# Seven block products in the input stage of a two-block transformer kernel

### What does this kernel compute?

```python
def rms_norm(x, g):
    xf = x.astype(jnp.float32)
    y = xf * lax.rsqrt(jnp.mean(xf * xf, axis=-1, keepdims=True) + EPS)
    return (y * g.astype(jnp.float32)).astype(x.dtype)
...
def first_block(x, mem, positions, ...):
    a0 = ATTN_WIDTH                       # 512; D_MODEL 1024, SEQ 512, float32
    ...
        h = rms_norm(x, g_pre_mix[l])
        proj = jnp.einsum('bsd,de->bse', h, w_in[l])

        q = proj[..., 0:a0].reshape(B, S, N_ATTN_HEADS, HEAD_DIM)
        k = proj[..., a0:2 * a0].reshape(B, S, N_ATTN_HEADS, HEAD_DIM)
        v = proj[..., 2 * a0:3 * a0].reshape(B, S, N_ATTN_HEADS, HEAD_DIM)
        q = apply_rope(q, positions)
        ...
        y_conv = short_gated_conv(b_gate, c_gate, u, conv_w[l])

        qx = proj[..., x0:x0 + XATTN_WIDTH]
        mem_kv = jnp.einsum('bmd,de->bme', rms_norm(mem, g_mem[l]), w_mem_kv[l])
        y_x = memory_cross_attention(qx, mem_kv)
        ...
        y = jnp.einsum('bse,ed->bsd', y, w_out[l])
        x = x + rms_norm(y, g_post_mix[l])

        h2 = rms_norm(x, g_pre_mlp[l])
        f = jnp.square(jax.nn.relu(jnp.einsum('bsd,df->bsf', h2, w_up[l])))
        f = jnp.einsum('bsf,fd->bsd', f, w_down[l])
        x = x + rms_norm(f, g_post_mlp[l])
    return x
...
def second_block(x, c, ctx, c_ctx, ...):
    # modulation, latent attention (mla), eight gated recurrent heads (hg),
    # w_out, then a mixture of 32 experts with 4 per token
    ...
def reference(...):
    x = first_block(x, mem, positions, ...)
    return second_block(x, c_2, ctx_2, ...)
```

### What was edited?

Of the input stage's six tiles the second query tile, both key tiles and the two value tiles (together, as two units of 512 columns by 256 tokens) become units of seven block products. VectorE sums the blocks of `h` once, GpSimd sums the weight blocks, ScalarE and VectorE combine. Both value tiles are read until the end of the stage. The eight rotary turns move with the values and now end behind the stage's last product. In the heads the order of tiles is changed, so that kept sums come later after their tile; four filler steps become six before each head's norm, with other slot counts; and the second rotary turn of the first latent group no longer waits for all of its stage.

```diff
@@ -137,10 +137,11 @@
         cols("w_q_b_2", 384 * g + 192, P, 6)
         cols("w_kv_b_2", 512 * g, 512, 2)
     for n in range(8):
-        for j, parts in enumerate(((C_HQ, C_ZF), (C_G, C_ZB), (C_V,), (C_P7, C_P8))):
-            out.append(("w_in_2", 0, DC, [(at + P * n, P) for at in parts], P * len(parts)))
-            if n and j >= 2:
-                out.extend([("sums", 0, DC, [], 2 * P)] * (4 - j if j == 2 else 1))
+        for parts in ((C_HQ, C_ZF), (C_V,), (C_G, C_ZB), None, None, (C_P7, C_P8), None):
+            if parts:
+                out.append(("w_in_2", 0, DC, [(at + P * n, P) for at in parts], P * len(parts)))
+            elif n:
+                out.append(("sums", 0, DC, [], 2 * P))
     for i in range(4):
         cols("w_out_2", 256 * i, 256)
     return out
@@ -150,7 +151,7 @@
 NT = len(WT)
 ROW_OF = {t: i for i, t in enumerate(t for t in range(NT) if WT[t][0] != "sums")}
 SUMS = [t for t in range(NT) if WT[t][0] == "sums"]
-SUMMED = [t - 1 if i % 3 == 2 else t - 3 for i, t in enumerate(SUMS)]
+SUMMED = [t - (3, 2, 1)[i % 3] for i, t in enumerate(SUMS)]
 HALF_TILE = SLOT // 2
 N_HALVES = 2 * len(SUMMED)
 STAGED = 3
...
@@ -232,13 +233,20 @@
         probs1, probsT1, masked = A.take(4 * T, 4), A.take(2 * T, 2), A.take(4 * T, 4)
         yconv = A.take(2 * T, 2)
         modrow = A.take(6 * 256)
+        by_block = lambda a: v3(a, 16)
+        side_cols = arena[:, DC * T + 2 * 4 * T + TT * 512:][:, 0:DC * T]
+        late_cols = arena[:, A.at - 6 * 256 - 6 * 1024:A.at - 6 * 256]
+        in_sums = by_block(side_cols)
+        in_weight_sums = [by_block(late_cols[:, 2048 * j:2048 * j + 2048]) for j in range(2)]
+        value_weight_sums = by_block(late_cols[:, 2048:6144])
+        in_first = [modrow[:, HALF * j:HALF * j + HALF] for j in range(2)]
+        in_two = [v3(modrow[:, 512 * j + 512:512 * j + 1024], 2) for j in range(2)]
         yatt = mem.rearrange("p a b -> p (a b)")
         yatt = v3(yatt[:, 0:4 * T], 4)
         yxa = v3(hm.rearrange("p a b -> p (a b)")[:, 0:2 * T], 2)
         A = Area(DC * TA)
         mix_out = A.take(DC * T, DC)
         ffn = [A.take(DC * T, DC) for _ in range(2)]
-        by_block = lambda a: v3(a, 16)
         down_sums, up_sums = by_block(A.take(DC * T)), by_block(A.take(DC * T))
         weight_sums = [v3(arena[:, DC * T:DC * TA], 16), A.take(16 * P, 16)]
         down_terms = [A.take(3 * HALF, 3) for _ in range(4)]
...
@@ -532,6 +540,9 @@
         stages = {}
         state = {"tile": 0}
 
+        def halves_of(dst):
+            return dst if isinstance(dst, tuple) else (dst[:, :, 0:HALF], dst[:, :, HALF:T])
+
         def next_tile(quick=False):
             t = state["tile"]
             state["tile"] += 2 if quick else 1
@@ -586,8 +597,18 @@
             seven.append(Seven(len(pairs), t, "head", None, None, ha, head_sums, both_of(to), sums_tile))
             pair(stage, [[([(t, None, None), (sums_tile, None, None)] * (7 * DC // 4), P, 0, HALF)]], [])
 
+        def in_quick(t, second, i, own, other):
+
+            seven_at[len(pairs)] = len(seven)
+            seven.append(Seven(len(pairs), t, "in", i, None, h, in_sums, (own, other), second))
+            used = [(t, None, None), (t if second is None else second, None, None)]
+            pair("in1", [[(used * (7 * DC // 4), P, 0, HALF)]], [])
+
         def weight_block(t, odd, m):
             return tile_ap(t)[:, odd:DC:2, P * m:P * m + P]
+
+        def value_sum(j):
+            return v3(value_weight_sums.rearrange("p a b -> p (a b)")[:, 1024 * j - 1024:1024 * j], 4)
 
         def token_block(src, half, odd):
             return src[:, odd:DC:2, HALF * half:HALF * half + HALF]
@@ -605,13 +626,15 @@
         plain = lambda w, k: w[:, k, :]
         for i in range(6):
             t = next_tile()
-            if i < 4:
-                to = q1 if i < 2 else k1
-                feature_pair("in1", [t], h, T, [to[:, 2 * (i % 2), :], to[:, 2 * (i % 2) + 1, :]])
-            else:
-                for j in (0, 2):
-                    token_pair("in1", t, h, [j, j + 1], plain, 256,
-                               [v1[:, j, 256 * (i - 4):256 * (i - 3)], v1[:, j + 1, 256 * (i - 4):256 * (i - 3)]])
+            to = q1 if i < 2 else k1
+            if i == 0:
+                feature_pair("in1", [t], h, T, [to[:, 0, :], to[:, 1, :]])
+            elif i < 4:
+                in_quick(t, None, i, to[:, 2 * (i % 2):2 * (i % 2) + 2, 0:HALF], to[:, 2 * (i % 2):2 * (i % 2) + 2, HALF:T])
+            elif i == 5:
+                for j in range(2):
+                    in_quick(t - 1, t, j, v3(v1[:, j, :], 2), v3(v1[:, j + 2, :], 2))
+        in_seven = len(seven)
         modv = v3(mod[:, :], 48)
 
         def modulation_set(i):
...
@@ -697,7 +720,7 @@
         mlp_seven = len(seven)
         for n in range(8):
             st, m = f"hg{n}", n % 2
-            ta, tb, tv = (next_tile() for _ in range(3))
+            ta, tv, tb = (next_tile() for _ in range(3))
             sa, sb = (next_tile() for _ in range(2)) if n else (None, None)
             tc = next_tile(quick=n)
 
@@ -763,17 +786,21 @@
                 n += 1
             return done, n
 
-        ROPE_STEPS = [4 * 2 * DC + 6 + 7 * r for r in range(8)]
+        wsum_count = [4 * (i + 1) - 4 * (i >= in_seven - 1) for i in range(mlp_seven)]
+        TILE_STEPS = 7 * DC // 2
+        VALUES_AT = 2 * DC + 3 * TILE_STEPS
+        ROPE_STEPS = [VALUES_AT + 6 + 7 * r for r in range(8)]
         SET = 4 * DC
         ONE_TILE = [5, 1, 5, 1, 3, 1]
         SIDE_SLOTS = ([SET, 0] + ONE_TILE + [SET, 0] + [8, 3, 8, 3, 7, 3] + [SET, 0] + [3, 1] * 4
                       + [SET, 0] + ONE_TILE + [SET, 0] + ONE_TILE + [SET, 0] + [0, 0] * 2)
         assert len(SIDE_SLOTS) == 48
         PAIR_SLOTS = [1] * 20
-        HEAD_SLOTS = [62, 7, 6, 4, 9] + [9, 9, 9, 8, 8, 8, 8] + [1]
+        HEAD_SLOTS = [62, 7, 6, 4, 9] + [9, 9, 9, 8, 8, 8, 7] + [2]
+        FIRST_HEAD_SLOTS = [67, 5, 5, 3, 8] + [9, 9, 9, 8, 8, 8, 7] + [2]
         MIX_FIRST, MIX_SECOND = range(4), range(4, DC)
         MIX_SLOTS = [16, 2, 1, 1, 4] + [2, 2, 3, 3, 3, 3, 3] + [1] + [1, 3, 8]
-        assert sum(HEAD_SLOTS) == 3 * 7 * DC // 2 + 8 * DC and sum(MIX_SLOTS) == DC * (DC - 1)
+        assert sum(FIRST_HEAD_SLOTS) == sum(HEAD_SLOTS) == 3 * 7 * DC // 2 + 8 * DC and sum(MIX_SLOTS) == DC * (DC - 1)
 
 
         NORMS = [("pre_mix", x, 8, T), ("mem", mem, 8, M), ("attn", yatt, 4, T), ("conv", yconv, 2, T),
...
@@ -1009,19 +1036,29 @@
             gp.dma_start(tokof.rearrange("(p n) o -> p (n o)", p=P),
                          zeros.bitcast(i32)[:, 0:N_ROWS // P]).then_inc(s_yclear, 16)
 
-            gp.wait_ge(s_modt, 1)
-            gp.wait_ge(s_norm, normed("xattn"))
-            for i, (_, t, *_) in enumerate(seven[:mlp_seven]):
+            for i, (_, t, *_, second) in enumerate(seven[:mlp_seven]):
+                if i == in_seven - 1:
+                    continue
+                if i == in_seven:
+                    gp.wait_ge(s_modt, 1)
+                    gp.wait_ge(s_norm, normed("xattn"))
                 w11, w12, w21, w22 = (weight_block(t, odd, m) for odd in range(2) for m in range(2))
                 t1, t2, t3, t4 = (weight_sums[i % 2][:, 4 * j:4 * j + 4, :] for j in range(4))
+                if i < in_seven:
+                    t1, t2, t3, t4 = (in_weight_sums[i % 2][:, 4 * j:4 * j + 4, :] for j in range(4))
                 gp.wait_ge(s_slot[t % RING], 16 * (t // RING + 1))
+                if second is not None:
+                    gp.wait_ge(s_slot[second % RING], 16 * (second // RING + 1))
+                    w11, w21 = (tile_ap(t)[:, odd:DC:2, :] for odd in range(2))
+                    w12, w22 = (tile_ap(second)[:, odd:DC:2, :] for odd in range(2))
+                    t1, t2, t3, t4 = (value_sum(j + 1) for j in range(4))
                 if i >= 2:
                     gp.wait_ge(s_pair, seven[i - 2].n + 1)
                 gp.tensor_tensor(t1, w12, w11, ALU.subtract).then_inc(s_wsum, 1)
                 gp.tensor_tensor(t3, w22, w12, ALU.subtract).then_inc(s_wsum, 1)
-                gp.wait_ge(s_wsum, 4 * i + 1)
+                gp.wait_ge(s_wsum, wsum_count[i] - 3)
                 gp.tensor_tensor(t2, w22, t1, ALU.subtract).then_inc(s_wsum, 1)
-                gp.wait_ge(s_wsum, 4 * i + 3)
+                gp.wait_ge(s_wsum, wsum_count[i] - 1)
                 gp.tensor_tensor(t4, w21, t2, ALU.subtract).then_inc(s_wsum, 1)
 
             gp.wait_ge(s_res, 1)
...
@@ -1272,18 +1309,30 @@
                     pe.wait_ge(s_slot[t % RING], 16 * (t // RING + 1))
                 pe.wait_ge(s_evac, n - 1)
 
+                values = part == "in" and sums_tile is not None
+                if values:
+                    blocks = [[tile_ap(tile)[:, odd:DC:2, :] for tile in (t, sums_tile)] for odd in range(2)]
+                    one = slice(P * seven[i].i, P * seven[i].i + P)
+                    w = lambda odd, m: blocks[odd][m]
```

(144 more changed lines are left out.)

### What does the profiler show before the change?

The page is one execution under the profiler, slowest core; times in us unless marked ns, Lnnn a source line. Parts: engine busy times, 40 slices in busy tenths (PEclk is TensorE's granted clock), DMA queues, the critical chain, the costliest instruction groups (busy, mean ns, idle before and its releaser), DMA issues.

```text
span 2848.5 us, 48895 instructions
## 1 busy us (share of the span) xinstructions
PE 2700.6 (95%) x20685; PEld 1703.3 (60%) x20685; DVE 1137.1 (40%) x2233; ACT 628.2 (22%) x1302; POOL 525.1 (18%) x555
## 2 busy tenths in 40 slices
PE   7998999999999999999999999998998989999996
PEld 3554788888765666888888864343433334333334
DVE  3444452334432331477777775221221122222225
ACT  0233110000112333444444453100010000000003
POOL 0000324444035562122222220000000000000002
PEclk9999999999999999999999999999999999999998
DMA  4345122222146562122222226999999999999996
GB/s 178 118 179 206 60 74 89 89 89 84 65 142 209 185 202 98 45 97 97 97 97 97 97 104 260 417 416 416 373 417 417 383 416 385 416 416 416 416 416 260
DMA packets 134459, 643.39 MB, mean 226 GB/s; under 512 B 17169, under 2 KB 32545, under 8 KB 84449
## 3 DMA queue, kind: packets, MB, share of 16 engines
q1 hardware_dynamic: 99440, 562.35, 49.4%
q0 software_dynamic: 18672, 66.89, 7.1%
q10 hardware_dynamic: 16128, 11.03, 1.2%
HBM read 598.23 MB, written 41.97 MB: 225 GB/s over the span
## 4 chain that ended last, share of the span: by engine, by line
PE 84%; DMA 8%; DVE 4%; issue 2%; ACT 1%; POOL 0%; ACTq 0%; SPq 0%; DVEq 0%; POOLq 0%
PE product_banks L1277 21%; PE product_banks L1163 19%; PE product_banks L1718 16%; PE product_banks L1725 9%; DMA space<-in_wgu 5%; PE score_banks L1598 2%; PE out_bank L1725 1%; PE out_bank L1444 1%; PE product_banks L1221 1%; DMA x<-in_wgu 1%; DMA space<-weight_sums_kept 1%; PE product_banks L1257 1%; PE score_banks L1425 1%; PE score_banks L1422 1%; PE product_banks L1422 1%
## 5 line engine op out<-in xcount | busy, mean ns | idle before, releaser
L1718 PE MATMUL product_banks<-space 128*32 128x512 f32 x4976 | 570.4, 606 | 50.3 <-issue 24.7
L1163 PE MATMUL product_banks<-space 128*128 128x256 f32 (+2 forms) x2384 | 605.7, 405 | 6.6 <-ACT space L1905 3.9
L1277 PE MATMUL product_banks<-space 128*128 128x256 f32 x2184 | 485.2, 380 | 0.9 <-issue 0.6
L1163 PEld LDWEIGHTS product_banks<-space 128*128 128x128 f32 x2384 | 384.7, 192 | 158.4 <-issue 123.0
L1277 PEld LDWEIGHTS product_banks<-space 128*128 128x128 f32 x2184 | 412.7, 190 | 57.2 <-issue 2.1
L1718 PEld LDWEIGHTS product_banks<-space 128*32 128x32 f32 x4976 | 157.7, 112 | 414.2 <-issue 348.9
L2828 DVE TENSOR_TENSOR sq<-product_banks,cst 128x512 f32<-128x512 f32 x85 | 58.4, 687 | 565.4 <-PE product_banks L1718 565.4
L1725 PE MATMUL product_banks<-space,rstd 128*32 128x256 f32 x4224 | 240.7, 380 | 2.8 <-DMA space<-in_wdn 1.6
L1067 POOL TENSOR_TENSOR space<-space 128x512 f32<-128x512 f32 x112 | 124.1, 1129 | 488.1 <-ACT space L2097 332.0
L1725 PEld LDWEIGHTS product_banks<-space,rstd 128*32 128x32 f32 x4224 | 134.8, 110 | 100.7 <-issue 12.9
L1083 POOL DMA_INDIRECT cst<-h_rows,space x22 | 21.1, 958 | 850.2 <-PE score_banks L1706 793.4
(11 more groups left out here) (444 smaller groups left out, 3139.1 us busy)
## 6 DMA issues: line engine op xcount, KB each, us to landing
space<-in_wgu SPq DMA_DIRECT2D x232, 1024.0 KB, 18.5
space<-in_wdn SPq DMA_DIRECT2D x116, 1024.0 KB, 21.4
space<-in_wt SPq DMA_DIRECT2D x104, 1024.0 KB, 4.9
x<-in_wgu SPq DMA_DIRECT2D x24, 1024.0 KB, 19.3
space<-in_wt POOLq DMA_DIRECT2D x42, 512.0 KB, 4.8
weight_sums_kept<-space POOLq DMA_DIRECT2D x42, 512.0 KB, 5.5
space<-weight_sums_kept SPq DMA_DIRECT2D x21, 1024.0 KB, 4.8
x<-in_wdn SPq DMA_DIRECT2D x12, 1024.0 KB, 24.5
```

What stands on the lines that cost most here:

```text
L1163: ins = nc.tensor.matmul(bank[0:rows, at:at + cols], lhsT, rhs, start=(i == 0), stop=(i == len(mm) - 1))
L1277: ins = nc.tensor.matmul(seven_banks[bank][:, HALF * m:HALF * m + HALF], weights[:, k, :], tokens[:, k, :], start=(k == 0), stop=(k == DC ...
L1718: ins = nc.tensor.matmul(bank[ROWS * g:ROWS * g + ROWS, :], xT_[:, k, :], w[:, 512 * g:512 * g + 512], start=(k == 0), stop=(k == DC - 1))
```

### How fast was the old version?

| | before |
|---|---|
| median of 3 runs | 2848.56 us (2848.13 to 2849.84) |
| profiled execution | 2850.57 us, span 2848.5 us |
| TensorE busy | 2700.6 us (95%) |
| VectorE busy | 1137.1 us (40%) |
| ScalarE busy | 628.2 us (22%) |
| GpSimd busy | 525.1 us (18%) |
| mean DMA rate | 226 GB/s |

### What was expected?

TensorE was taken to bound the input stage; about 5 us net there, most of a 2.9 us latent wait and 1 us of squares waits made 8 us off 2848.6 us: 2840.8 us, range 2836 to 2847 us.

### What happened to the run time?

New time over old: 0.9946, so faster.

| | before | after |
|---|---|---|
| median | 2848.56 us (2847.29 to 2849.84, 5 runs) | 2832.89 us (2830.24 to 2837.01, 5 runs) |
| ratio, 95% interval | | 0.9946 [0.9931, 0.9960] |
| profiled execution | 2850.57 us, span 2848.5 us | 2830.24 us, span 2828.5 us |
| TensorE busy | 2700.6 us | 2687.6 us |
| GpSimd busy | 525.1 us | 551.2 us |

A forecast was written before the change was run, and what follows sets the result against it.

The forecast's parts named there:

- the longer lead and new tile order give 1 us of the 9.4 us of waits for squares: After the input stage: more filler steps ahead and the changed order of tiles should take 1 us of 9.4 us of waits.
- 9 us off TensorE: Input stage: three feature tiles save 4.7 us and the values 4.3 us of TensorE's work, together 9.0 us.
- 4.3 us of waiting at the stage's end: Input stage's end: attention waits about 4.3 us for three VectorE operations, the last evacuation and the condition product; 0.75 us idle before.
- 5 us net: Input stage: net gain of about 5 us, after part of the saving comes back as waiting at the stage's end.
- the nine of the forecast: Input stage's end: nine products followed the last rotary turn before; now the turn follows the last product.
- most of 2.9 us of waiting: Latent heads: the moved rotary turn should take most of a wait of 2.9 us.
- late modulation tile: Slower case: the tile holds up the side stage by 3 us more; with block stalls 2854 us; slower by over 0.2% given 0.07.
- stalls of the block products: Slower case, input stage: interleaved VectorE and ScalarE work falls behind, stalling each of five block products by about 2 us.

### Why the time fell by twice the forecast

- **The main cause of the result is in the recurrent heads, which the forecast put at 1 us: three short waits of TensorE, met once in each of seven heads, are gone or nearly so.** With the heads' tile order, lead and slots alone the kernel took 0.43% less (ratio 0.9957 [0.9940, 0.9973]), about 12 us of the 15.7 us. In its trace each head is 1.85 us shorter. Before, TensorE waited three times in each head: 0.6 us for a kept weight sum's DMA, 0.5 us for VectorE's squares, 0.4 us for the last mask product. Over seven heads that is 4.0, 3.7 and 2.7 us, 10.4 us in all; in the trace after the first and third are gone and two waits of the second kind (1.3 us) are left. A wait costs a little more than its idle time: one of 0.51 us delayed the next products by 0.67 us.
- **The step that failed** is the term "the longer lead and new tile order give 1 us of the 9.4 us of waits for squares". It was mis-sized, and its mechanism was incomplete: the part measured about 12 us. The 9.4 us were the sum of 18 waits from 100 to 1640 us; in the heads the wait for squares is 3.7 us, of which 2.4 us went. The sum over the whole stretch hid that it comes once a head, and that both edits aim at just such waits. The kept sums' wait stood on the page as 4.0 us of idle time before 672 records, and the last mask product's in the list of waits; neither was in the forecast's sum.
- **Why the order frees the DMA wait.** In the kernel before, the last kept sum of a head goes to the slot of the gates' tile, which is free once the second block product is done: the trace has that load issued at 1358.02 us, for a product that then started at 1362.84 us after 0.51 us of waiting. With the values' tile in that slot, read only ahead of the block products, the load goes out right behind the tile before it, at 1330.09 us, which is 14 us earlier in the head. The order alone took the seven waits (4.0 us) away and left the others. The queue's loads in that head, first before, then after:

```profile
1358.02 0.32 SPq L913 DMA_DIRECT2D space<-weight_sums_kept  x1
```

```profile
1329.65 0.33 SPq L942 DMA_DIRECT2D space<-in_wt  x1
1330.09 0.37 SPq L940 DMA_DIRECT2D space<-weight_sums_kept  x1
```

- **Why the lead frees the other two.** Two more products of the next head stand in front of the squares' sum, 0.87 us of work where 0.53 us of idle time was, and the last slot gives two products where one stood ahead of the mask product. Lead and slots alone gained 1.01 us a head, but at the start of the first head 2.4 us of waiting became 3.7 us, with half clock for 6.8 us behind it in that trace in place of 3.4 us; the timed runs gained 0.13%. Which of the two, lead or slots, frees which wait is read from the timeline; they were not timed apart.
- **The input stage was right in its mechanism, and its size can't be told from the forecast's.** The forecast had 9 us off TensorE, 4.3 us of waiting at the stage's end where 0.75 us stood, and 5 us net. The trace has the first scores 6.0 us earlier, with a wait of 3.4 us. (The last rotary turn had eight products behind it before, in 16 records, not the nine of the forecast.) Then 1.5 us are lost that the forecast didn't have, which leaves 4.6 us. 1.0 us of them is ScalarE's table load of 1.28 us for the exponentials: it ran beside the first scores before, and now starts only behind them, so that TensorE waits 2.67 us and not 1.69 us. (Before, it stood right behind an evacuation that ScalarE no longer has there; that this is why it moved is read from the rows and was not tested.) 0.5 us is half clock in the second scores. With the input stage alone the kernel took 0.11% less (ratio 0.9989 [0.9979, 0.9999]), about 3 us, and 5 us lie inside the interval.
- **The latent turn**: the forecast had most of 2.9 us of waiting go. It went, and in the trace the four products behind it took 2.8 us instead of 5.4 us too, since the granted clock had stood at 0.5 from 879 to 886 us. By the timed runs the turn alone is worth 0.12% (ratio 0.9988), about 3.4 us. Three idle products put into the wait kept the clock up in the trace and won 2.7 us there, but nothing that could be measured over ten executions (ratio 0.9997 [0.9988, 1.0007]). The forecast left the clock out and came close to the mean; that the clock adds nothing in most executions isn't shown, as the interval of the turn alone (0.9978 to 0.9997) holds both 3 and 6 us.
- **The sum.** The three parts measured alone multiply to 0.9989 x 0.9957 x 0.9988 = 0.9934, against 0.9946 [0.9931, 0.9960] together: they add up, without an interaction that the noise would show. The feared late modulation tile and the stalls of the block products did not show: the products of the stage ran without a gap.

### What carries over to other kernels?

A wait of 0.5 us that a loop of heads, layers or blocks meets on each turn can be worth more than the large stage that everyone looks at: divide each line of the list of waits by its count, and hold each edit against the lines that it touches. Test a reordering per turn of the loop by matching the same product in two traces; the distance per turn settles it even where the total is noisy. A gain of clock seen in one trace is that execution's: price a removed wait by its length and a little more, and let timed runs say whether the clock adds to it. Where a change takes an engine's last work off the end of a stage, look at what that engine did right behind it, such as a table load that it had in hand early.

### What did the runs show of the hardware?

The granted clock fell to half (1.2 GHz) behind stretches with idle time, and not always at the same ones. A wait of 3.7 us at the first head was followed by half clock with the heads' part alone and not with the whole change. Waits of 1.46 and 0.55 us were followed by half clock with the input stage alone, while the kernel before (0.40 and 0.97 us at that place) kept the full one. The clearest pair is the kernel before and the one with only the latent turn moved, which run the same instructions up to 860 us: between 125 and 128 us the first was granted 0.50 and the second 1.00, behind the same waits of 0.75 and 1.69 us, and the 64 records there took 5.05 us against 3.66 us. The Trainium skill, page "TensorE: Matmul & The Clock Gate", section "What's actually happening", says that the monitor behind the clock runs freely and doesn't start with the kernel, so that the point of change differs between executions of one kernel. This pair of traces agrees that it differs (0.50 and 1.00 over the same instructions); no run here shows its cause.

GpSimd and VectorE slowed each other in the input stage. Timeline of the kernel after, VectorE's token sums, then GpSimd's weight sums at the same time:

```profile
30.88 2.28 DVE L2405 TENSOR_TENSOR space<-space 128x1024 f32<-128x1024 f32 x1
33.09 2.28 DVE L2408 TENSOR_TENSOR space<-space 128x1024 f32<-128x1024 f32 x1
35.40 1.23 DVE L2410 TENSOR_TENSOR space<-space 128x1024 f32<-128x1024 f32 x1
```

```profile
28.61 1.27 POOL L1058 TENSOR_TENSOR space<-space 128x512 f32<-128x512 f32 x1
29.84 2.24 POOL L1060 TENSOR_TENSOR space<-space 128x512 f32<-128x512 f32 x1
```

A sum of this size took VectorE 1.23 us alone and 2.28 us beside GpSimd's, and GpSimd's 1.27 us became 2.24 us. The Trainium skill, page "SBUF — State Buffer", section "SBUF: two separate sides", has the two engines take turns at a pair of ports, one instruction at a time, where VectorE reads two operands; the trace agrees, with about 1.0 us added on either side. It cost nothing here: TensorE was busy with the first tile until 40.5 us.
